# Expert weights of a decoder step: each partition takes neighbouring rows as one 16 KB run

### What does this kernel compute?

```python
mod = jax.nn.silu(c) @ lp['w_ada'] + lp['b_ada']
sh1, sc1, g1, sh2, sc2, g2 = ...
h = _layernorm(x) * (1.0 + sc2) + sh2          # 520 x 1024
# router: h @ moe_wr (1024 x 32), top 4 of 32 experts for each token; rows are grouped by expert
def expert_block(args):
    rows, e = args
    gu = x[rows] @ wgu[e] + bgu[e]             # wgu[e]: 1024 x 2048
    gt, up = jnp.split(gu, 2, axis=-1)
    gt = jnp.minimum(gt, SWIGLU_LIMIT)
    up = jnp.clip(up, -SWIGLU_LIMIT, SWIGLU_LIMIT)
    return ((up + 1.0) * gt * jax.nn.sigmoid(SWIGLU_ALPHA * gt)) @ wd[e] + bd[e]   # wd[e]: 1024 x 1024
```

### Which lines change?

The rows of an expert's weights are dealt to the 128 partitions in another order. Before, partition p took row p of each 128; now it takes two neighbouring rows of gate/up, or four of down, which lie together in DRAM as 16 KB. The token rows, the router's weights and the bias columns are put in the matching order.

```diff
 def expert_gate_up(sp, io, G, b, q, e):
-    sp.dma_start(G["wgu"][b][:, 2 * q:2 * q + 2].rearrange("p k s n -> p k (s n)"),
-                 io["moe_wgu"][0, ds(e, 1), q * 256:q * 256 + 256, :]
-                 .rearrange("a (k p) n -> p (a k) n", p=128)).then_inc(G["gu_in"][b][q], 16)
+    sp.dma_start(G["wgu"][b][:, 2 * q:2 * q + 2].rearrange("p k s n -> p (k s n)"),
+                 io["moe_wgu"][0, ds(e, 1)].rearrange("a (g q f i) n -> q (a g) f (i n)", g=4, q=NQ, i=2)[q])\
+        .then_inc(G["gu_in"][b][q], 16)
 
 def expert_down(sp, io, G, b, p, e):
-    sp.dma_start(G["wd"][b][p].rearrange("p (k n) -> p k n", n=D), io["moe_wd"][0, ds(e, 1), p * 512:p * 512 + 512, :]
-                 .rearrange("a (k p) n -> p (a k) n", p=128)).then_inc(G["d_in"][b][p], 16)
+    sp.dma_start(G["wd"][b][p].unsqueeze(1), io["moe_wd"][0, ds(e, 1), p * 512:p * 512 + 512, :]
+                 .rearrange("a (p k) n -> p a (k n)", k=4)).then_inc(G["d_in"][b][p], 16)
...
-            wr_rows = io["moe_wr"][0].rearrange("(u j g f) n -> u j f g n", u=2, j=4, g=4)
+            wr_rows = io["moe_wr"][0].rearrange("(g j f i) n -> i j f g n", g=4, j=NQ, i=2)
...
+            cols = bgu.rearrange("e (s u p j) -> e s u j p", s=2, u=2, j=4)
             for c in range(2 * FF // 128):
-                m = pe.transpose(ps[:, 7, c * E:(c + 1) * E], bgu[:, c * 128:(c + 1) * 128], ident[0:E, 0:E])
+                m = pe.transpose(ps[:, 7, c * E:(c + 1) * E], cols[:, c // 8, c // 4 % 2, c % 4], ident[0:E, 0:E])
...
-                for g in range(4):
-                    L(v.scalar_tensor_tensor(turned[:, g], plain(x, g), mv[0:r, 0:1], plain(m[0:r, 2], g),
+                for i in range(2):
+                    L(v.scalar_tensor_tensor(turned[:, i], plain(x, i), mv[0:r, 0:1], plain(m[0:r, 2], i),
                                              ALU.subtract, ALU.mult))
...
-                    blocks = wgu[b][:, k].rearrange("p s (u j c f) -> p s u j c f", u=2, j=4, c=BLK)
+                    rows = xT[:, KD // 2 * (k % 2) + q, :]
+                    blocks = wgu[b][:, k].rearrange("p s (u c x) -> p s u c x", u=2, c=BLK)
                     for c in range(BLK):
-                        m = pe.matmul(ps[32 * c:32 * c + 32, p, 0:256].rearrange("r (s j f) -> r s j f", s=2, j=4),
-                                      xT[:, k, :], blocks[:, :, p, :, c, :], start=(k == 0), stop=(k == KD - 1))
+                        m = pe.matmul(ps[32 * c:32 * c + 32, p, 0:256].rearrange("r (s x) -> r s x", s=2),
+                                      rows, blocks[:, :, p, c, :], start=(k == 0), stop=(k == KD - 1))
...
-                v.transpose(gs[:, p], ps[:, p, 0:256]).then_inc(gu_ev, 1)
+                v.transpose(gs[:, p].rearrange("p (s j f) -> p s j f", s=2, j=4),
+                            ps[:, p, 0:256].rearrange("p (s f j) -> p s j f", s=2, j=4)).then_inc(gu_ev, 1)
```

More of the change, by code:

```diff
@@ L2651, in _ @@
                 norm(x, r, 2 * s + 1)
-                turned = hh.rearrange("p (g j f) -> p g j f", g=4, f=32)
-                plain = lambda a, g: a.rearrange("p (j g f) -> p g j f", g=4, f=32)[:, g]
-                for g in range(4):
-                    L(v.scalar_tensor_tensor(turned[:, g], plain(x, g), mv[0:r, 0:1], plain(m[0:r, 2], g),
+                turned = hh.rearrange("p (g i n) -> p i g n", g=4, i=2)
+                plain = lambda a, i: a.rearrange("p (g n i) -> p i g n", g=4, i=2)[:, i]
+                for i in range(2):
+                    L(v.scalar_tensor_tensor(turned[:, i], plain(x, i), mv[0:r, 0:1], plain(m[0:r, 2], i),
                                              ALU.subtract, ALU.mult))
-                for g in range(4):
-                    L(v.scalar_tensor_tensor(turned[:, g], turned[:, g], rstd[0:r], plain(m[0:r, 1], g),
+                for i in range(2):
+                    L(v.scalar_tensor_tensor(turned[:, i], turned[:, i], rstd[0:r], plain(m[0:r, 1], i),
                                              ALU.mult, ALU.add))
```

### Where does the old version spend its time?

One profiled execution on the slowest core, in us unless ns is written; L12 is line 12 of the kernel. 1 busy time (PEld: TensorE's weight loads), 2 busy tenths in 40 slices (PEclk: granted clock), 3 DMA queues, 4 the chain that ended last, 5 costly groups with the idle time before them and its releaser, 6 DMA issues. The chain is left out here.

```text
span 2032.1 us, 51829 instructions
## 1 busy us (share of the span) xinstructions
PE 1616.0 (80%) x20898; PEld 1107.1 (54%) x20899; DVE 918.4 (45%) x2313; ACT 241.3 (12%) x633; POOL 265.7 (13%) x515
## 2 busy tenths in 40 slices
PE   5999988787676658359988689689799889897665
PEld 4888787674453234336655356456466556564321
DVE  3253255557866737744433234234334334333218
ACT  1211211154450000100000000000000000000000
POOL 2000000132024000001111011111111111111030
PEclk8999999695788679569998799889899999998766
DMA  9652100416002435459999999999991989979983
GB/s 333 230 183 64 38 12 20 183 53 269 1 1 75 176 138 216 187 208 411 410 413 414 414 396 396 415 412 411 413 410 63 413 327 413 411 313 411 416 302 125
DMA packets 132048, 533.17 MB, mean 262 GB/s; under 512 B 19611, under 2 KB 36048, under 8 KB 97474
## 3 DMA queue, kind: packets, MB, share of 16 engines
q1 hardware_dynamic: 110426, 474.66, 59.2%
q0 software_dynamic: 19952, 56.76, 7.4%
q10 hardware_dynamic: 1600, 0.79, 0.2%
HBM read 509.20 MB, written 24.95 MB: 263 GB/s over the span
## 5 line engine op out<-in xcount | busy, mean ns | idle before, releaser
L2860 PE MATMUL ps<-wgu,xTm 128*32 128x256 f32 x10112 | 607.5, 398 | 96.2 <-DMA wgu<-in_moe_wgu 84.0
L2860 PEld LDWEIGHTS ps<-wgu,xTm 128*32 128x32 f32 x10112 | 401.2, 115 | 291.5 <-issue 157.1
L2928 DVE STREAM_TRANSPOSE gs<-ps 128x256 f32<-128x256 f32 x158 | 71.1, 450 | 446.6 <-PE ps L2860 446.6
L2873 PE MATMUL ps<-wd,aT 128*32 128x256 f32 x2528 | 163.3, 401 | 77.8 <-issue 44.3
L597 PE MATMUL ps<-hT,w_ring 128*128 128x260 f32 (+2 forms) x768 | 174.9, 389 | 2.0 <-DVE hT L640 2.0
L2873 PEld LDWEIGHTS ps<-wd,aT 128*32 128x32 f32 x2528 | 92.4, 114 | 145.9 <-issue 119.8
L597 PEld LDWEIGHTS ps<-hT,w_ring 128*128 128x128 f32 (+2 forms) x768 | 140.9, 185 | 31.8 <-issue 4.5
L2821 POOL COPY gidx<-rowtok 128x1 int32 (+1 forms) x79 | 14.3, 181 | 825.9 <-DVE xTm L2921 825.9
L2954 DVE COPY orow<-ps 128x256 f32 x79 | 33.6, 425 | 195.9 <-PE ps L2873 195.9
L2905 ACT ACTIVATE ones<-hx 128x128 f32<-128x128 f32 x79 | 24.5, 310 | 747.6 <-DVE hx L2932 747.6
L2817 POOL DMA_INDIRECT xg<-h_dram,gidx x79 | 79.6, 1007 | 64.6 <-POOL gidx L2821 64.6
(11 more groups left out here) (664 smaller groups left out, 1846.0 us busy)
## 6 DMA issues: line engine op xcount, KB each, us to landing
wgu<-in_moe_wgu SPq DMA_DIRECT2D x128, 2048.0 KB, 25.1
wd<-in_moe_wd SPq DMA_DIRECT2D x32, 2048.0 KB, 34.4
room<-in_moe_wd SPq DMA_DIRECT2D x16, 2048.0 KB, 31.9
mixT<-in_moe_wd SPq DMA_DIRECT2D x16, 2048.0 KB, 31.9
ada_ring<-in_w_ada SPq DMA_DIRECT2D x11, 2048.0 KB, 8.9
w_ring<-in_w_in SPq DMA_DIRECT2D x10, 1024.0 KB, 6.1
outbuf<-orow POOLq DMA_DIRECT2D x79, 128.0 KB, 8.1
outbuf<-zD SPq DMA_DIRECT2D x8, 512.0 KB
```

The source lines that it names most:

```text
L2860: m = pe.matmul(ps[32 * c:32 * c + 32, p, 0:256].rearrange("r (s j f) -> r s j f", s=2, j=4), xT[:, k, :], blocks[:, :, p, :, c, :], start ...
L2873: m = pe.matmul(ps[32 * c:32 * c + 32, 6, 0:256], aT[:, k, :], wd[b][k // 4][:, k % 4, 256 * c:256 * c + 256], start=(k == 0), stop=(k == ...
L2928: v.transpose(gs[:, p], ps[:, p, 0:256]).then_inc(gu_ev, 1)
```

### How long did it take before?

| | |
|---|---|
| time, median of 3 | 2032.03 us |
| span of the profiled execution | 2032.1 us |
| experts' matmuls, first to last | 892 to 1945 us |
| TensorE busy in 892 to 1945 us | 889.66 us |
| DMA share and rate in 892 to 1945 us | 0.94, 377 GB/s |
| TensorE waited for gate/up weights / for down weights | 84.0 us, 28 times / 30.6 us, 14 times |
| SyncE waited for TensorE to free gate/up buffers | 346.2 us, 59 times |

### What was predicted before the run?

The prediction took the weight stream as the bound, with gate/up on four engines. Expert 1's start at 885 us, 2780 for 31 experts, 50 for gathers and stores, 15 last chunk and 88 tail gave about 3810; it predicted 3800 us, 3600 to 3960.

### What happened to the run time?

The edit cost 105.6% of the run time.

The kernel after takes 4186.9 us in the median of four runs (4162.8 to 4307.7), against 2031.7 us before: 2.056 times as long, with an interval of 2.046 to 2.067. (The ratio leaves out disturbed runs, so it lies a little under that of the medians.) The profiled execution took 4162.8 us, its span 4161.1 us.

What follows compares the result with a forecast made beforehand.

Steps and rivals of the forecast that it cites:

- two stores of the kernel before: State store (8 x 4 runs): about half of the DMA busy; chunk's store (4 x 32 runs): share 0.26, four engines of 16.
- the same four engines would be used each time: Experts' gate/up loads: expected on four of 16 DMA engines, the same four for every load.
- matmuls and VectorE would not matter: Experts' stage: the weight stream sets the time; the matmuls keep their 256 columns.
- 88 to 91.5 us per expert: Experts' stage: one engine carries 2.36 MB of gate/up and down per expert at 25.8 to 26.8 GB/s.
- the 10 us that it was given: Experts' stage: the down load's part of each expert's time, 0.26 MB on one of the four engines.
- The first expert's loads take some 82 us: Start of the experts' weights: loads begin at 760 us, take some 82 us, and the router's stores queue behind them.
- the estimated 885: After the router's stores: expert 1 starts near 885 us.
- 885 + 2780 + 50 + 15: Up to the last matmul: expert 1's start, 31 experts, gathers and stores on the same engines, the last chunk, in us.
- The tail: After the last matmul: 88 us to the kernel's end, taken from the kernel before.
- The rival of the prediction: Gate/up loads: the queue spreads the 128 runs over all 16 engines, about 2010 us; chance of faster 0.10, same 0.04.

### Why the prediction had the cause and the direction, and not the size

**The main cause of the measured outcome: the new gate/up load runs on four of the 16 DMA engines, because its source has an outer dimension of 4.** The prediction said so from two stores of the kernel before, and it is shown. While the first expert's gate/up runs alone (830 to 840 us) the DMA's share is 0.25 and the rate 108 GB/s, and over the experts TensorE waits 1978.6 us for gate/up where it waited 84.0 us. With the source dealt so that 128 is the outer dimension, still in 16 KB runs, the kernel took 2013.5 us instead of 4186.9. With eight groups instead of four it took 3392.0 us, at a share of 0.51 between 1255 and 1265 us. The Trainium skill's page "DMA: Bandwidth & Descriptors" (section "Why a DMA increments its semaphore by 16 and not by 1") says that the slowest dimension on both sides sets the number of engines; these runs agree, with 0.25 for four groups and 0.51 for eight.

**That the same four engines would be used each time** held too: four gate/up pieces were issued one behind the other and the share stayed at 0.25.

**That matmuls and VectorE would not matter** held. The median matmul is 379 ns before and after, and the transpose, which now reads with a stride, takes 450 ns in both. TensorE's granted clock had a mean of 0.64 over 1080 to 4070 us, against 0.93 in the experts' stage before: it stood at the lower of its two levels (1.2 and 2.4 GHz; 0.50) in the stretches in which TensorE mostly waited. That followed from the waits, as the DMA, not TensorE, sets the pace.

**What failed is the term "88 to 91.5 us per expert": it put at nothing what the down load on the other twelve engines costs gate/up on the four.** It gave each of the four engines the full 25.8 to 26.8 GB/s for its gate/up and its share of the down load, whatever the others did meanwhile. Measured are 99.8 us for an expert. Without the down loads an expert took 80.2 us, right for the gate/up part (2.10 MB at 26.2 GB/s); so the down load costs 19.6 us, twice the 10 us that it was given. While a down load runs on the other engines beside gate/up, all 16 are busy and move 222 GB/s (a burst), with packets of about 1200 ns instead of 613.

The kernel with the down loads back in 4 KB runs shows where the second 10 us go. Its down and gate/up packets can be told apart by size, its bursts ran at 223 GB/s, and it took 4128.2 us, so the length of the down runs isn't the reason. The four engines' own down packets, 64 on each for an expert, ran outside the bursts at 160 ns: 10 us, as predicted. Their 128 gate/up packets averaged 693 ns, where without down loads they averaged 620 ns: 9 us more for an expert, lost while the other twelve engines worked on the down load. That the same split holds in the kernel after is argued from its equal bursts, since there both loads have 16 KB packets.

**"The first expert's loads take some 82 us" failed too.** They took 101 us, from 760.5 to 861.3 us: they ran at 61 GB/s at first, with packets of 1212 ns though no down load was under way, and at 108 GB/s only after some 60 us. The router's stores queued behind them, as forecast, but longer: VectorE stood still until 863 us, as its timeline shows.

```profile
862.96 1.23 DVE L2644 TENSOR_TENSOR wgu<-ps,wgu 128x1024 f32<-128x1024 f32 x1 [72.72 <-DMA h_dram<-wgu]
```

Expert 1's loads were issued from 907.7 us instead of the estimated 885. Issuing them also held SyncE, whose last issue of the router's stage ran until 968.8 us, so that the first matmul came only at 983.8 us:

```profile
941.59 27.23 SPq L2404 DMA_DIRECT2D mixT<-in_moe_wd  x1
```

The prediction did not have that wait, but it cost nothing at the end. From 907.7 us until the last packet of the weights at 4080 us, SyncE's queue kept at least 2.9 engines busy in every 5 us, and after the first expert's two chunks TensorE had to wait for expert 1's weights all the same, as its timeline shows:

```profile
1025.07 6.31 PE L2862 MATMUL ps<-wgu,xTm 128*32 128x256 f32 x80 [14.01 <-DMA wgu<-in_moe_wgu]
```

The sum, then: its terms put the last matmul at 885 + 2780 + 50 + 15 = 3730 us, and it came at 4078. Of these 348 us, 23 are the later start of expert 1's loads, 907.7 instead of 885. The other 325 are the slower stream: from there to the last matmul it took 3170 us, where the terms had 2780 + 50 + 15 = 2845. The 9 us of each expert make some 280 of them. The tail of 83 us was as forecast (88).

**The rival of the prediction**, that the runs spread over all engines and the kernel takes about 2010 us, describes the load with the outer dimension of 128 well (2013.5 us), but not the load that was written.

**What is argued, and what is open.** With each gate/up load cut into four of 32 partitions, all 16 engines were busy and the kernel took 2745.8 us, at 219 GB/s with packets of 1201 ns. With all 128 partitions written and the reads moved close together it took 2013.1 us, at 421 GB/s. So 16 engines that write into 32 partitions at a time halved each other, and reading close together did not; that a way into SBUF is what they share is the likeliest reading, not a shown one. The Trainium skill's page "SBUF — State Buffer" (section "Door 1: The DMA port swizzle") says that partitions 0 to 31 reach eight of 16 ports and gives about 218 GB/s as the limit for them; the run with four loads agrees, with 219. By that table of the Trainium skill's page two pairs of the four engines would share ports at the start, and the 61 GB/s there agrees, at about half of 108. But the four groups also lie 2 MB apart in DRAM, and no run parts that from the way into SBUF for the slow start. Nor does that table explain by itself why in the bursts all engines are slowed and not only those beside the four. No run here took that apart, and it stays open.

### What carries over to other kernels?

Before a load is given longer runs, look at the outermost dimension of both of its sides: the number of engines hung on it here, and with 16 the kernel took 1% less than before, with four twice the time. A transfer that already runs that way in the kernel shows up in the stretches as a DMA share of a quarter or a half with nothing else under way, so the price can be read before the change is built. And a sum over engines should not give full rate to each one when loads of different spread run together: here the mix went at half rate, and the four engines that set the pace lost 9 us for each expert while the other twelve moved theirs.

### What did the runs show of the hardware that was not expected?

- The durations of 16 KB packets lay mostly near two values, 613 ns and about twice that. Sixteen busy engines moved 422 GB/s when each load wrote all 128 partitions, and 219 GB/s when it wrote 32.
- Halved packets can recover by themselves: four engines alone rose from 61 GB/s at 770 us to 108 GB/s at 830 us, under one and the same stream of loads, and their 16 KB packets went from 1212 to 613 ns.
- A load on twelve engines halved another load on the other four: with 4 KB packets on the twelve (333 ns instead of 159), the 16 KB packets on the four took 1160 ns instead of 613.
- 16 KB runs brought little over 4 and 8 KB on 16 engines: 422 against 412 GB/s between 1000 and 1100 us, and 0.990 of the kernel's time.
